# Front of a two-layer backbone kernel: tile norms moved ahead of the table transposes

## The chip, the cores and the metric

One Trainium2 chip; the same program runs on all 8 cores, each on its own part of the batch, and no core waits for another. The metric is the device time of one execution in microseconds, that of the slowest core. Three runs of the kernel before gave 1455.34, 1457.78 and 1458.06, median 1457.78.

## What is computed

Two trunk layers over 2048 tokens of 1024 channels on each core. Cut to what matters here:

```
pos:    xs = x_sample + grid_pos_embed(...)
layer:  mod = silu(cond) @ w_mod + b_mod;  shift, scale, gate = split(mod)
        h = rmsnorm(x, norm_g) * (1 + scale) + shift
        u, gate_a, q, k, v, gate_b, g_low, m_a, m_b = split(h @ w_in)
        y_a = S5(u):  h_t = A h_(t-1) + B u_t,  y = Re(C h) + D u  (both directions)
        y_a = gelu(y_a) * sigmoid(y_a @ w_glu + b_glu) * silu(gate_a)
        y_b = rmsnorm(GLA(q, k, v, g_low)) * silu(gate_b)
        merged = sigmoid(m_a) * (y_a @ w_pa) + sigmoid(m_b) * (y_b @ w_pb)
        x = x + gate * (merged @ w_o)
out:    rmsnorm(x, final_norm_g), final S5 and GLA states of the prompts
```

## The kernel before

Channels lie on the partitions: x comes as four tiles of 512 tokens (`XT`, 8 x 512 columns of f32), the normed and modulated input is `hT` (8 blocks of 2048, bf16).

**The front** of layer 0 (everything ahead of the U stage) runs through one list, `FRONT` (line 848), that TensorE, ScalarE and VectorE each walk in the same order, each doing its own share. Its items are: `m` (a product of silu(cond) with one block of w_mod, into one or two columns of PSUM bank 7, line 789), `x` (VectorE adds the position embedding to tile n, line 889), `n` (the norm of tile n: ScalarE's squares, line 820, TensorE's sum, line 825, ScalarE's Ln and Exp, lines 829 and 833, VectorE's scaling, line 837), `sq` and `rt` (the two halves of that norm), `mod` (VectorE adds up shift and scale), `h` (ScalarE writes tile n of hT, line 844), `D` (VectorE computes table BtT n of the S5 layer, six operations, lines 954 to 964), and `B` (table piece n: TensorE transposes BtT n in two halves of eight 128 x 128 blocks, line 1070, ScalarE copies each half into a staging buffer `stg`, line 1079, SyncE stores it to `tb_bt`, line 633).

Two staging buffers serve the B pieces in turn, so ScalarE's copy of half i of piece b waits for the landing of the store of half i of piece b-1. TensorE's transposes of piece b wait for ScalarE's copies of piece b-1. The first `NBF` pieces use PSUM banks 0 and 1, the later ones banks 6 and 7, which are free while the U stage uses banks 0 to 5. VectorE's table b waits for the transposes of piece b-2.

**The U stage** (`pe_u`, line 1135, matmuls at line 1150) makes u in 16 steps of 16 matmuls, ScalarE copies each step's bank (line 1181), then 64 transposes (line 1159) and their copies (line 1186) follow. It needs all of hT. Then come the **S5 input** (`pe_x`, 16 steps, line 1202), the **gates** (`pe_gates`: 32 steps of 8 matmuls, line 1322, ScalarE's Silu behind them at line 1292; then 16 steps at line 1334), and the **S5 output** (`pe_y`, lines 1362 and 1368). The lists `IN_U`, `IN_X` and `IN_G` (from line 435) say behind which step of these stages TensorE and ScalarE do a B piece or a Z piece; a Z piece (line 1098, copied at line 1108) makes a part of the convolution kernel from table GTc. VectorE computes eight GTc tables after its eight BtT tables, each from the third on after the Z piece and the store of the one two before, and then runs the S5 recurrence (lines 1242 to 1273), whose second pass waits for ScalarE's copies of the states (line 1287); these stand from gate step 31 on. Twelve more modulation products are done within the stages, at U steps 10 and 13, S5 input steps 3, 5, 9, 11 and 15 and gate steps 0, 4, 8, 12, 14, 16, 18, 20 and 22. They use PSUM bank 7 as well, so each first waits (`Z_BEFORE`) for ScalarE's copy of the last Z piece placed at or before it, or of B piece 7 where there is none.

**Weights** come through a ring of 7 buffers. GpSimd issues the loads in order (line 540), block i once block i-7 has been used for the last time. Blocks are 8 early modulation blocks, two of U, then gate and late modulation blocks mixed in order of use.

**SyncE** issues the rest in a hand-written order (`prog_sp`, line 2036 on): x tiles, the stores of piece 0, of K0 and of pieces 1 to 3, the store of `AA`, pieces 4 to 7 with the loads of `Bt` between them; then for each Z piece the store of GTc and of K, then the loads of GT and of `Tz` (line 707). ScalarE and VectorE write over the place of the early tables in the U stage, so both wait (`s5_space`, `small_end`) for the store of AA before their first write there.

Of the kernel before, what the change touches and what calls it, by code (L numbers as in the profile page):

```python
# [14 lines left out]
D = 1024  # L15
# [58 lines left out]
def build(known=None):  # L74
# [206 lines left out]

    def b_bank(l, b, i):
        return PSB[i] if (l, b < NBF) == (0, True) else PSB[6 + i]
    NBF = 4

    pang, pt1, pt2 = TAB[0].pos

# [55 lines left out]
    def hTs(kt, t0, n):  # L343
# [88 lines left out]

    IN_U = [{0: [("B", 5, 0), ("B", 5, 1)], 5: [("B", 6, 0), ("B", 6, 1)], 8: [("B", 7, 0), ("B", 7, 1)], 11: [("Z", 0, 0)], 12: [("Z", 0, 1)], 14: [("Z", 1, 0)], 15: [("Z", 1, 1)]},
            {4: [("Z", 2, 0)], 5: [("Z", 2, 1)], 8: [("Z", 3, 0)], 9: [("Z", 3, 1)], 12: [("Z", 4, 0)], 13: [("Z", 4, 1)], 15: [("Z", 5, 0)]}]
    IN_X = [{0: [("Z", 2, 0)], 1: [("Z", 2, 1)], 6: [("Z", 3, 0)], 7: [("Z", 3, 1)], 12: [("Z", 4, 0)], 13: [("Z", 4, 1)]},
            {0: [("Z", 5, 1)], 3: [("Z", 6, 0)], 4: [("Z", 6, 1)], 10: [("Z", 7, 0)], 11: [("Z", 7, 1)]}]
    IN_G = [{1: [("Z", 5, 0)], 2: [("Z", 5, 1)], 5: [("Z", 6, 0)], 6: [("Z", 6, 1)], 9: [("Z", 7, 0)], 10: [("Z", 7, 1)]}, {}]

    blocks = []

# [397 lines left out]
    def act_norm_out(l, tt, xt):  # L840
        act.wait_ge(s_mod, l, "gs")
        for c in range(8):
# [2 lines left out]
        s_hT.inc(ins, l, tt)  # L845


    FRONT = [("m", 0), ("m", 1), ("x", 0), ("D", 0), ("n", 0), ("B", 0), ("m", 2), ("x", 1), ("D", 1), ("n", 1), ("B", 1), ("m", 3), ("x", 2), ("D", 2), ("n", 2), ("B", 2),
             ("m", 4), ("m", 5), ("m", 6), ("m", 7), ("x", 3), ("mod", 0), ("D", 3), ("sq", 3), ("h", 0), ("rt", 3), ("B", 3), ("h", 1), ("h", 2), ("B", 4), ("h", 3), ("D", 4), ("D", 5), ("D", 6), ("D", 7)]

    def act_pos():
        s_posa.inc(act.on(act.i.activation(freq[:], pidx[:, 0:2], AF.Exp, scale=-math.log(10000.0) / 256.0), s_const, "pidx"), "freq")
# [205 lines left out]
    def pe_b(l, b, i):  # L1058
        d = b % 2
        pe.wait_ge(s_tv, l, "BtT", b)  # L1060
        if (l, b) == (0, NBF):
            pe.wait_ge(s_mod, 0, "gs")
# [72 lines left out]
    def pe_u(l):  # L1135
# [3 lines left out]
        else:  # L1139
            pe.wait_ge(s_tv, 0, "K0", 1)  # L1140
            pe.wait_ge(s_ta, 0, "stg", NBF - 1, 1)
            pe.wait_ge(s_nrt, 0, NTT - 1)
# [892 lines left out]
    def prog_sp():  # L2035
# [3 lines left out]
        sp_b(0, 0, 0)  # L2039
        sp_b(0, 0, 1)  # L2040
        sp_k0(0)
        for b in range(1, 4):
            for i in range(2):
                sp_b(0, b, i)
        sp_aa(0)
        for b in range(4, 8):
            for i in range(2):
                sp_b(0, b, i)
            if b == 4:
                sp_bt_in(0, 0)  # L2050
                sp_bt_in(0, 1)
            if b >= 5 and b % 2 == 1:
                sp_bt_in(0, b // 2)
# [220 lines left out]
```

## Time and profile before

| | us |
|---|---|
| median of three runs | 1457.78 |
| the profiled execution's own time | 1455.0 |
| span of its slowest core (4) | 1453.6 |
| spans of the eight cores | 1440.5 to 1453.6 |
| TensorE busy (slowest core) | 1122.8 (77%) |
| VectorE busy | 966.5 (66%) |
| ScalarE busy | 668.6 (46%) |
| chain that ended last | PE 51%, DVE 23%, ACT 12%, issue 7%, DMA 6% |

The span runs from the first to the last instruction of the slowest core; the execution's own time is 1.4 us more. The shares are means over stages that have different limits, and the edit touches only the first 240 us, so the rows below are from there. In timeline rows the numbers are start and duration in us, then engine, line, operation, output and input; the bracket says how long the engine stood idle before it and what released it.

### The profile page before, as it was taken

What the parts mean: (1) busy time and instruction counts of PE and PEld (TensorE: products, weight loads), DVE (VectorE), ACT (ScalarE), POOL (GpSimd) and SP (SyncE); (2) the same over time, 40 slices, a digit from 0 to 9 for tenths busy, and PEclk for the clock granted to TensorE, in tenths of its full rate; (3) what the DMA queues carried; (4) which work ended last, traced back from release to release, by engine and by line L of the source; (5) the groups of instructions that cost most, each with busy time, mean ns of one, the idle gap of its engine ahead of it and who ended that gap; (6) DMA issues with size and microseconds to landing.
All of it is one profiled execution on the core that took longest, in us unless ns stands there. A gap on an engine that the chain in (4) does not pass through costs nothing.

```text
span 1453.6 us, 21203 instructions; the slowest of 8 cores (1440.5 to 1453.6 us)
## 1 busy us (share of the span) xinstructions
PE 1122.8 (77%) x7550; PEld 628.8 (43%) x7648; DVE 966.5 (66%) x1421; ACT 668.6 (46%) x1150; POOL 129.0 (9%) x175
## 2 busy tenths in 40 slices
PE   0324898777976675898979698997877677999995
PEld 0214764335443454444434286444443455444442
DVE  5979779493544568899666785994555566435556
ACT  2347653163656665133315747364556564122242
POOL 2920011100000002000000000000000000000000
PEclk9756989888999655899999899998998755999998
DMA  9994699942120111546783955933120300369114
GB/s 168 196 142 140 145 168 165 144 87 66 26 30 16 34 36 31 91 66 102 174 188 105 178 181 135 98 68 93 26 30 15 52 27 22 59 115 217 16 58 174
DMA packets 181398, 141.09 MB, mean 97 GB/s; under 512 B 53744, under 2 KB 154672, under 8 KB 180272
## 3 DMA queue, kind: packets, MB, share of 16 engines
q1 hardware_dynamic: 94736, 98.74, 26.8%
q0 software_dynamic: 86560, 41.00, 24.0%
q8 instruction: 63, 1.03, 0.3%
q14 instruction: 39, 0.32, 0.1%
HBM read 136.96 MB, written 43.75 MB: 124 GB/s over the span
## 4 chain that ended last, share of the span: by engine, by line
PE 51%; DVE 23%; ACT 12%; issue 7%; DMA 6%; SPq 1%; another core or an unknown queue 0%; DVEq 0%; ACTq 0%; POOL 0%; POOLq 0%
PE ps L1873 8%; PE ps L1944 7%; PE ps L1875 5%; PE ps L1150 4%; PE ps L1471 4%; PE ps L1464 3%; PE ps L1322 3%; DMA wbf<-w_in 2%; DVE T L1242 2%; PE ps L1098 2%; PE ps L1409 2%; DVE T L1244 2%; DMA tb_bt<-stg 2%; ACT hT L844 2%; PE ps L1202 1%
## 5 line engine op out<-in xcount | busy, mean ns | idle before, releaser
L1873 PE MATMUL ps<-hT,wbf 128*128 128x512 bf16 x748 | 181.6, 382 | 12.3 <-DVE tAb L1914 9.0
L1895 ACT ACTIVATE sg<-ps 128x512 f32<-128x512 f32 x96 | 57.3, 597 | 190.0 <-PE ps L1875 184.8
L1322 PE MATMUL ps<-hT,wbf 128*128 128x512 bf16 x497 | 118.8, 397 | 5.6 <-DMA wbf<-w_in 4.4
L1944 PE MATMUL ps<-mg,wbf 128*128 128x512 bf16 x502 | 112.6, 383 | 8.3 <-DVE mg L1915 7.8
L1873 PEld LDWEIGHTS ps<-hT,wbf 128*128 128x128 bf16 x768 | 73.5, 98 | 103.0 <-issue 20.2
L540 POOL DMA_DIRECT2D wbf<-w_in x42 | 37.1, 886 | 682.5 <-PE ps L1875 258.2
L1914 DVE TENSOR_TENSOR tAb<-sg,ps 128x512 f32<-128x512 f32 x64 | 43.9, 687 | 60.2 <-ACT sg L1895 59.1
L1944 PEld LDWEIGHTS ps<-mg,wbf 128*128 128x128 bf16 x512 | 50.2, 98 | 69.9 <-issue 10.7
L1322 PEld LDWEIGHTS ps<-hT,wbf 128*128 128x128 bf16 x512 | 50.4, 101 | 67.9 <-issue 15.6
L1984 DVE SCALAR_TENSOR_TENSOR xo<-ps,gate_l,xo 128x512 f32<-128x512 f32 x64 | 46.7, 747 | 43.9 <-PE ps L1944 42.4
L1150 PE MATMUL ps<-wbf,hT 128*128 128x256 bf16 x512 | 62.6, 283 | 16.9 <-ACT hT L1999 9.8
L1875 PE MATMUL ps<-ya,wbf 128*128 128x512 bf16 x250 | 65.2, 402 | 11.1 <-DVE yb L1789 9.4
L1572 DVE TENSOR_TENSOR_SCAN CS<-maskc,LSP 128x512 f32<-128x512 bf16 x32 | 37.4, 1212 | 49.5 <-ACT LSP L1538 49.5
L1464 PE MATMUL ps<-hT,wbf 128*128 128x512 bf16 x240 | 67.8, 429 | 3.0 <-issue 2.8
L1471 PE MATMUL ps<-wbf,hT 128*128 128x256 bf16 x512 | 62.0, 275 | 10.4 <-ACT VT L1540 10.4
L825 PE MATMUL ps<-sq,onesD 128*128 128x512 bf16 x91 | 28.5, 456 | 52.4 <-ACT sq L820 46.4
L1150 PEld LDWEIGHTS ps<-wbf,hT 128*128 128x128 bf16 x512 | 57.5, 146 | 20.8 <-issue 19.2
L1875 PE MATMUL ps<-yb,wbf 128*128 128x512 bf16 x254 | 65.7, 381 | 0.2
L2005 ACT ACTIVATE sq<-xo 128x512 bf16<-128x512 f32 x64 | 38.1, 622 | 49.8 <-DVE xo L1984 49.5
L1471 PEld LDWEIGHTS ps<-wbf,hT 128*128 128x128 bf16 x512 | 48.6, 98 | 21.7 <-issue 13.6
L1579 DVE TENSOR_TENSOR QE<-ps,LSP 128x512 bf16<-128x512 f32 x32 | 20.8, 691 | 54.9 <-ACT LSP L1544 54.9
L1611 PE MATMUL ps<-VT,KET 128*64 128x128 bf16 x256 | 23.8, 274 | 42.2 <-DVE Tst L1637 34.1
(262 smaller groups left out, 2291.3 us busy)
## 6 DMA issues: line engine op xcount, KB each, us to landing
wbf<-w_in POOLq DMA_DIRECT2D x32, 512.0 KB, 8.2
wbf<-w_mod POOLq DMA_DIRECT2D x24, 512.0 KB, 17.1
xt<-x SPq DMA_DIRECT2D x4, 2048.0 KB, 45.3
tb_bt<-stg SPq DMA_DIRECT2D x32, 256.0 KB, 2.8
Bt<-tb_bt SPq DMA_DIRECT2D x8, 1024.0 KB, 6.9
GT<-tb_gt SPq DMA_DIRECT2D x16, 512.0 KB, 5.2
xo<-x SPq DMA_DIRECT2D x4, 2048.0 KB, 17.1
xs_scr<-xo SPq DMA_DIRECT2D x4, 2048.0 KB, 11.7
```

Source lines behind the costliest of these rows:

```text
L1150: mm = pe.i.matmul(PS[s % 6][:, wb * 256:(wb + 1) * 256], V(hT, 8 * T, kt * T + s, [[16, 128]]), wv[wb][:, kt, :], start=(kt == 0), stop=( ...
L1322: mm = pe.i.matmul(PS[q % 6][:], wv[:, kt, (oc % 2) * 128:(oc % 2 + 1) * 128], hTs(kt, tt * 512, 512), start=(kt == 0), stop=(kt == 7))
L1464: mm = pe.i.matmul(PS[bank][:], wv[:, kt, :], hTs(kt, tt * 512, 512), start=(kt == 0), stop=(kt == 7))
L1471: mm = pe.i.matmul(PS[5][:, ni * 256:(ni + 1) * 256], hTs(kt, (n + ni) * 128, 128), wv[:, kt, :], start=(kt == 0), stop=(kt == 7))
L1572: s_lgv.inc(v.tensor_tensor_scan(ci, maskc[:], li, 0.0, ALU.mult, ALU.add), l, c, d, tt, "cs")
L1873: pe.i.matmul(b1[:], wm[:, kt, oc2 * 128:(oc2 + 1) * 128], hTs(kt, tt * 512, 512), start=(kt == 0), stop=(kt == 7))
L1875: mm = pe.i.matmul(b2[:], wp[:, kt, oc2 * 128:(oc2 + 1) * 128], src[:, kt * T + tt * 512: kt * T + (tt + 1) * 512], start=(kt == 0), stop= ...
L1895: s_ma.inc(act.i.activation(SG[q % 2][:], PS[(q % 2) * 2][:], AF.Sigmoid), l, part, b, oc2, tt)
L1914: s_mv.inc(dve.on(dve.i.tensor_tensor(tAb[:], SG[q % 2][:], ps2[:], ALU.mult), s_ma, l, part, b, oc2, tt), l, part, b, oc2, tt)
L1944: mm = pe.i.matmul(PS[q % 6][:], wv[oc // 2][:, kt, (oc % 2) * 128:(oc % 2 + 1) * 128], mg[:, kt * T + tt * 512: kt * T + (tt + 1) * 512], ...
L1984: s_wov.inc(dve.on(dve.i.scalar_tensor_tensor(xs, PS[q % 6][:], gate_l[:, oc:oc + 1], xs, ALU.mult, ALU.add), s_wom, l, tt, oc), l, tt, oc)
L2005: s_nsq.inc(act.i.activation(sq1[:, c * 512:(c + 1) * 512], XO[tt][:, c * 512:(c + 1) * 512], AF.Square), l + 1, tt, c)
```

## The change

In `FRONT`, pieces B3 and B4 leave the list, B1 stands behind the norm of tile 2 and B2 behind the last block of hT. The position adds of tiles 2 and 3 follow one another, tables 2 and 3 come later, and the four h items stand together. `NBF` falls from 4 to 2. In `IN_U`, pieces 3 to 7 stand behind U steps 0, 1, 4, 7 and 10 (before: 5 to 7 behind 0, 5 and 8), Z pieces move two places later in layer 0 throughout. On SyncE the store of AA comes after piece 2 instead of piece 3. Layer 1 is untouched.

```diff
-    NBF = 4
+    NBF = 2
...
-    IN_U = [{0: [("B", 5, 0), ("B", 5, 1)], 5: [("B", 6, 0), ("B", 6, 1)], 8: [("B", 7, 0), ("B", 7, 1)], 11: [("Z", 0, 0)], 12: [("Z", 0, 1)], 14: [("Z", 1, 0)], 15: [("Z", 1, 1)]},
+    IN_U = [{0: [("B", 3, 0), ("B", 3, 1)], 1: [("B", 4, 0), ("B", 4, 1)], 4: [("B", 5, 0), ("B", 5, 1)], 7: [("B", 6, 0), ("B", 6, 1)], 10: [("B", 7, 0), ("B", 7, 1)], 13: [("Z", 0, 0)], 14: [("Z", 0, 1)]},
...
-    IN_X = [{0: [("Z", 2, 0)], 1: [("Z", 2, 1)], 6: [("Z", 3, 0)], 7: [("Z", 3, 1)], 12: [("Z", 4, 0)], 13: [("Z", 4, 1)]},
+    IN_X = [{0: [("Z", 1, 0)], 1: [("Z", 1, 1)], 6: [("Z", 2, 0)], 7: [("Z", 2, 1)], 12: [("Z", 3, 0)], 13: [("Z", 3, 1)]},
...
-    IN_G = [{1: [("Z", 5, 0)], 2: [("Z", 5, 1)], 5: [("Z", 6, 0)], 6: [("Z", 6, 1)], 9: [("Z", 7, 0)], 10: [("Z", 7, 1)]}, {}]
+    IN_G = [{1: [("Z", 4, 0)], 2: [("Z", 4, 1)], 5: [("Z", 5, 0)], 6: [("Z", 5, 1)], 9: [("Z", 6, 0)], 10: [("Z", 6, 1)], 13: [("Z", 7, 0)], 14: [("Z", 7, 1)]}, {}]
...
-    FRONT = [("m", 0), ("m", 1), ("x", 0), ("D", 0), ("n", 0), ("B", 0), ("m", 2), ("x", 1), ("D", 1), ("n", 1), ("B", 1), ("m", 3), ("x", 2), ("D", 2), ("n", 2), ("B", 2),
-             ("m", 4), ("m", 5), ("m", 6), ("m", 7), ("x", 3), ("mod", 0), ("D", 3), ("sq", 3), ("h", 0), ("rt", 3), ("B", 3), ("h", 1), ("h", 2), ("B", 4), ("h", 3), ("D", 4), ("D", 5), ("D", 6), ("D", 7)]
+    FRONT = [("m", 0), ("m", 1), ("x", 0), ("D", 0), ("n", 0), ("B", 0), ("m", 2), ("x", 1), ("D", 1), ("n", 1), ("m", 3), ("x", 2), ("x", 3), ("D", 2), ("n", 2), ("B", 1),
+             ("m", 4), ("m", 5), ("m", 6), ("m", 7), ("sq", 3), ("mod", 0), ("h", 0), ("rt", 3), ("h", 1), ("h", 2), ("h", 3), ("B", 2), ("D", 3), ("D", 4), ("D", 5), ("D", 6), ("D", 7)]
...
-        for b in range(1, 4):
+        for b in range(1, 3):
             for i in range(2):
                 sp_b(0, b, i)
         sp_aa(0)
-        for b in range(4, 8):
+        for b in range(3, 8):
```

## Rows read from the trace of the kernel before

**Rows 1.** The view of the cores: span and mean granted clock.
```profile
core 4: 1453.6 us, clock 0.866
...
core 6: 1442.9 us, clock 0.867
```

**Rows 2.** The chain of waits over the front, core 4: start, us, what.
```profile
53.64 27.64 DMA tb_bt<-stg
```

**Rows 3.** The timeline of ScalarE over the front, core 4.
```profile
77.10 1.07 ACT L1079 COPY stg<-ps 128x512 bf16<-128x512 bf16 x2 [10.91 <-DMA tb_bt<-stg]
...
82.32 3.63 ACT L820 ACTIVATE sq<-xt 128x4096 bf16<-128x4096 f32 x1
...
125.83 5.76 ACT L844 ACTIVATE hT<-xt,modv,gs 128x512 bf16<-128x512 f32 x8
```

**Rows 4.** The same timeline on core 6.
```profile
70.77 1.07 ACT L1079 COPY stg<-ps 128x512 bf16<-128x512 bf16 x2 [3.51 <-DMA tb_bt<-stg]
```

**Rows 5.** The timeline of VectorE over the front, core 4.
```profile
70.66 4.49 DVE L889 TENSOR_TENSOR xt<-xt,pet 128x2048 f32<-128x2048 f32 x2
...
91.20 4.49 DVE L837 TENSOR_TENSOR xt<-xt,rstd 128x2048 f32<-128x2048 f32 x2 [8.85 <-ACT rstd L833]
...
122.67 1.23 DVE L954 TENSOR_TENSOR g<-apwk,bbar 128x1024 f32<-128x1024 f32 x1 [0.17 <-DVE BtT L964]
```

**Rows 6.** The timeline of TensorE over the U stage, core 4.
```profile
131.73 3.50 PE L1150 MATMUL ps<-wbf,hT 128*128 128x256 bf16 x16 [7.11 <-ACT hT L844]
...
135.96 8.90 PE L1150 MATMUL ps<-wbf,hT 128*128 128x256 bf16 x80
144.70 1.06 PE L1070 MATMUL ps<-ident_b,BtT 128*128 128x128 bf16 x16
...
157.51 0.98 PE L1098 MATMUL ps<-GTp,bbk 64*16 64x240 bf16 x8
...
169.06 3.75 PE L1159 MATMUL ps<-ident_b,bufB 128*128 128x128 bf16 x64
```

**Rows 7.** The chain of waits over the gate stage, core 4.
```profile
240.72 31.77 DMA wbf<-w_in
```

**Rows 8.** The timeline of TensorE, last gate weights and S5 output, core 4.
```profile
272.89 4.43 PE L1322 MATMUL ps<-hT,wbf 128*128 128x512 bf16 x10 [4.37 <-DMA wbf<-w_in]
...
330.94 1.01 PE L1362 MATMUL ps<-Tz,Ut 128*128 128x256 bf16 x4 [13.78 <-ACT Eb L1287]
```

**Rows 9.** The timeline of VectorE, first and second pass of the recurrence, core 4.
```profile
219.87 0.43 DVE L1231 COPY AAx<-AAs 128x512 f32<-128x512 f32 x1
...
291.27 0.69 DVE L1273 TENSOR_TENSOR E<-T,T 128x512 f32<-128x512 f32 x1 [18.22 <-ACT Eb L1287]
```

**Rows 10.** DMA issues at 23.04 (x) and 38.17, core 4: KB, us to landing.
```profile
xt<-x SPq DMA_DIRECT2D x1, 2048.0 KB, 49.6
wbf<-w_mod POOLq DMA_DIRECT2D x1, 512.0 KB, 48.1
```

**Rows 11.** The timeline of TensorE on core 6: U stage, last gate weights, S5 output.
```profile
125.75 3.61 PE L1150 MATMUL ps<-wbf,hT 128*128 128x256 bf16 x16 [7.11 <-ACT hT L844]
...
259.35 15.66 PE L1322 MATMUL ps<-hT,wbf 128*128 128x512 bf16 x64 [3.17 <-DMA wbf<-w_in]
...
316.50 1.01 PE L1362 MATMUL ps<-Tz,Ut 128*128 128x256 bf16 x4 [13.86 <-ACT Eb L1287]
```

**Rows 12.** DMA issues of the table stores, core 4: from 76, then from 110.
```profile
tb_bt<-stg SPq DMA_DIRECT2D x2, 256.0 KB, 12.3
...
tb_bt<-stg SPq DMA_DIRECT2D x4, 256.0 KB, 2.7
```

**Rows 13.** The timeline of SyncE's queue in the gate stage, core 4.
```profile
236.98 25.79 SPq L707 DMA_DIRECT2D Tz<-tb_k  x8
```

**Rows 14.** The timeline of GpSimd's weight issues, core 4.
```profile
221.94 0.88 POOL L540 DMA_DIRECT2D wbf<-w_in  x1 [17.54 <-PE ps L1322]
```

**Rows 15.** The same timeline on core 6.
```profile
215.60 0.88 POOL L540 DMA_DIRECT2D wbf<-w_in  x1 [17.54 <-PE ps L1322]
```

## The prediction

> **What bounds the kernel now.** I read the cores first: the slowest, core 4, spans 1453.6 us and core 6 spans 1442.9 [rows 1]. The time is that of the slowest core, so for each step it matters on which cores it acts. Next I read the chain of waits of core 4 over the front (all before the U stage). It runs through one store: the first table piece, issued at 49.2, takes 27.64 us to land behind the x loads [rows 2]. The timeline of ScalarE shows who pays: it waits 10.91 us for that landing before the copies of piece 1, and starts the squares of tile 2 only at 82.32, after the second half of piece 1 [rows 3]. On core 6 the same wait is 3.51 us [rows 4]. VectorE had tile 2 ready at 70.66 + 4.49 = 75.15 [rows 5]. After that, ScalarE's copies of pieces 3 and 4 (twice the 1.07 us of a half piece) stand between the blocks of hT, which ends at 125.83 + 5.76 = 131.6 [rows 3]; TensorE starts the U stage at 131.73 [rows 6].
>
> The second thing to see lies later. In the gate stage the chain sits 31.77 us in one weight load [rows 7]. TensorE gets its last gate weights at 272.89, and the S5 output matmuls start at 330.94 [rows 8], 58.05 later. VectorE's chain stands 18.22 us, to 291.27, waiting for a copy that ScalarE makes only after those gates [rows 9]. So VectorE has slack there and the weight queue has none. A shorter front is worth what it brings forward of that queue.
>
> **The front, tile norms first.** Core 4, step by step; an estimated time is marked by "about".
> Up to tile 1 nothing moves. Tile 2's position add ends at 75.15. Piece 1 no longer stands ahead of its squares, so they start at about 75.2, 7.1 us earlier. From squares to the start of the scaling on VectorE takes 91.20 - 82.32 = 8.9 us [rows 3, 5], so the factor is there at about 84.1. VectorE now does tile 3's add first (its data landed at 23.04 + 49.6 = 72.6 [rows 10], so no wait), to 79.6, then table 2. A table is six operations of 1.23 us, 7.4 us in all [rows 5]: to 87.0. The scaling of tile 2, 4.49 us, ends at about 91.4, and the modulation vector follows at 91.7; its last weight block landed at 38.17 + 48.1 = 86.3 [rows 10], in time. ScalarE meanwhile: factor to 84.1, piece 1 (its store waits were over at 77.1 and 81.4 [rows 3], so now they cost nothing), squares of tile 3 from 86.2 to 89.8. Then h of tile 0 from 91.7 to 97.4, factor 3 in 1.4 us, and three tiles of h at 5.7 us: end at about 115.9, against 131.6. **The front gains 15.7 us on core 4.** On core 6, where the wait was short, h would also end near 116.5; its U stage started at 125.75 [rows 11], so it gains 9.
>
> **The U stage.** Before: 131.73 to 169.06, 37.3 us [rows 6], with three pieces (B), four Z pieces and two small products for modulation. Five steps lie between 135.96 and 144.70, so one costs 1.75 us, the first 3.5; a B pair costs 0.9 and a Z 0.92, their rows less some overlap. After: five B pairs and two Z. In pure work that is +1.8 - 1.85, nothing. New are waits. Two pieces follow in steps 0 and 1: TensorE writes piece 4 into the banks that ScalarE has yet to empty of piece 3, and ScalarE's first copy of U has a new cover to wait for. SyncE now issues the store of AA after the stores of piece 2, at about 118.2, and ScalarE waits for it (it lies ahead of U's buffer): about 121. Then ScalarE copies U step 0 (0.6) and piece 3 (2.05): to 123.7, TensorE's piece 4 ends at 124.2 where it could have ended at 122.75: 1.45 us. Piece 7's table is the second: VectorE's tables 3 to 7 start at 103.3 after the last scaling. Table 5 waits for piece 3's transposes at 120.1, and 6 and 7 follow at 7.5 us: ready at about 142.65, TensorE stands 0.9 us. Third, the modulation product at step 10 waits for the copies of piece 7, which now precede it directly: 1.7 us. Fourth, the one at step 13 waits for the copy of the Z piece just ahead of it: 1.3. Last, step 15 has no Z behind it to hide its last copy: 0.6. Sum 5.9. **End at 115.9 + 37.3 + 5.9 = 159.1, against 169.06: 9.9 left** on core 4, and about 3 on core 6. The stores in this stretch landed in 2.7 us [rows 12]; that keeps each copy's wait short. Where weights loaded beside them they took 12.3 [rows 12]: the upper bound, a rival below.
>
> **The S5 input and gate stages.** Each Z piece comes two pieces later in the schedule. The input stage holds six as before. The gates hold eight in place of six: +1.85 us. The product at gate step 14 now follows Z 7 directly and waits for its copy: +1.2. Core 4 is then 6.9 us ahead at step 15. The tables for Z follow VectorE: the last BtT ends 2.2 us earlier than before, and from there on each table waits for a Z and a store; the last ends at about 217.8 instead of 219.8 [rows 9]. Each is ready before its Z in the new place, by 5 us or more. So SyncE's load of Tz, which follows Z 7 and began at 237.0 [rows 13], moves by only 1 to 3 us.
>
> **The weight queue** decides. The run of six blocks up to the second gb block starts when the first gate weights are used up: 221.94 on core 4 [rows 14]. That lies before the wait at step 14, so it moves by the full 9.9, to 212.0. The run took 272.89 - 221.94 = 51 us, 8.5 a block. Kept at 51, the last lands at 263. But three blocks now run before Tz starts, and the other three are issued from 232.1 on (before, the last of them at 240.72 [rows 7]), after step 15; at 8.5 us each, and some 1.5 more for the first, the last lands at 259. At the 7.3 us a block of core 6, from 215.60 to 259.35 [rows 11, 15], it would be 255. I take 259, with ends 253 and 263. VectorE's floor: tables end 217.8, its first pass takes 53.2, so it stands ready at 271.0 while the copy it waits for comes at 259 + 17.2 = 276; not the bound. **The S5 output starts at 259 + 58 = 317**, against 330.94 on core 4 and 316.50 on core 6 [rows 8, 11].
>
> What the rows show is above: 8.5 us a block, most of them beside Tz. The Trainium skill, in DMA: Bandwidth & Descriptors, Queues, rings and completion order, says that each engine takes turns between the queues at packet size; by that rule blocks ahead of Tz run fast and those beside it slow whatever their issue order, which is what I summed; without it the 51 us would simply be kept, 4 us worse.
>
> **The sum.** From the S5 output to the end core 4 needs 1453.6 - 330.94 = 1122.7 us and core 6 needs 1126.4 [rows 1, 8, 11]. Nothing behind is edited. All cores now start level, as the long store wait that set them apart is off the path, so the slowest is one that needs the longer rest: 317 + 1126.4 = 1443.4. That is 10.2 less than 1453.6. Core 4 itself would gain 14; core 6 nothing. The profiled execution took 1455.0, 1.4 more than its span, and becomes 1444.8. It lies 2.8 below the median of three, 1457.8; against that median, **1447.6**.
>
> **Rivals.**
> (a) The queue runs freely ahead of Tz and the last block lands near 253 or earlier. VectorE's floor of 271 then comes close, and the S5 output starts near 311: gain 14 to 17, 1441 to 1444. For: three blocks have 20 us to themselves. Against: the other three can't be issued before step 15, beside Tz.
> (b) Level cores load at once. The weight run costs more on all, the gain falls to 0 to 6, 1452 to 1458. For: before, the cores reached this stage up to 8 us apart, and core 6 with its early start had the shortest run. Against: the slowest core had 51 us already with others ahead of it. The Trainium skill (HBM Reference, Specifications) says that two cores of a pair share the bandwidth of their memory. By that rule starting level costs something here; no run so far shows how much.
> (c) The edit does not shorten the front (x of tile 3 late, or the modulation's weights): h would end where it did, and the time stays within 0.2%. Against: landings at 72.6 and 86.3 [rows 10].
> (d) Slower: the chain piece, store, landing, next copy, next piece in the U stage. From piece 3 to 7 it runs four times, each landing + 1.1 us. At 2.7 it is hidden; at 12.3 piece 7 comes at 172 instead of 143.5, U ends 28 us later, at 187, which is 18 us behind the kernel before: about 1475. It decides from a landing of 8 us on. Against: weights for this stretch are issued at about 87, as mod products 4 to 7 end, and have landed before 110.
>
> **How the numbers follow.** Forecast, gain 6 to 14: 0.56. (a) 0.11. (b) 0.18, half of it a gain above 0.2%. (c) 0.06, and (d) with other losses 0.09. About 0.2% (2.9 us) is what a measurement of this kernel can tell from no change. Faster: 0.56 + 0.11 + 0.09 = 0.76; same: 0.09 + 0.06 = 0.15; slower 0.09. The range reaches from 1441, the far end of (a), to 1456, through most of (b); it leaves out (c), part of (b) and (d).
>
> **What would show it.** ScalarE's squares of tile 2 at 75 and no wait for a tb_bt store ahead of them; last hT at 116; U stage from 116 to 159 with waits of 1 to 2 us at pieces 4 and 7 and the products of steps 10 and 13; the last gb block between 253 and 262; S5 output at 317 on all cores within some 5 us. I am wrong if the landings in the U stage exceed 5 us, if the last gb block lands after 265, or if the rest behind the S5 output changes by more than 4 us.

## The result, and the profile after

The changed kernel takes 1467.79 us (median of 20 runs) where the kernel before took 1460.12 in the same session: a ratio of 1.0055, 95% interval 1.0037 to 1.0073. The ratios in this document compare only executions in which no die showed a lower granted clock and a longer time than the other. The changed kernel is slower by some 8 us; the forecast was a gain of 10, 1447.6, and the range to 1456 missed it. The profiled execution took 1468.12 us, and its slowest core is now core 1. The view of the cores, changed kernel:

```profile
core 1: 1467.1 us, clock 0.859
...
core 4: 1448.9 us, clock 0.868
```

Core 4, the slowest before [rows 1], even became 4.7 us shorter; so one core's gain says little, and I go by the mean of the eight profiled cores as well. Every entry below is the start of a stage on TensorE, in us; "last gb block" is the second of the two gb weight blocks.

| start of | before, mean of 8 | after, mean of 8 | after, core 1 | forecast |
|---|---|---|---|---|
| U stage | 128.3 | 116.3 | 116.0 | 115.9 |
| transposes behind U | 166.1 | 170.1 | 172.3 | 159.1 |
| last gb block in use | 267.2 | 275.6 | 279.5 | 259 |
| S5 output | 324.8 | 333.1 | 337.7 | 317 |

**The front** came out as forecast, to about 1 us. The timeline of ScalarE on core 4, changed kernel, beside [rows 3]:

```profile
75.66 3.62 ACT L820 ACTIVATE sq<-xt 128x4096 bf16<-128x4096 f32 x1 [9.05 <-DVE xt L889]
...
92.13 5.75 ACT L844 ACTIVATE hT<-xt,modv,gs 128x512 bf16<-128x512 f32 x8 [2.32 <-DVE gs L805]
...
99.13 17.01 ACT L844 ACTIVATE hT<-xt,modv,gs 128x512 bf16<-128x512 f32 x24
```

The squares begin 6.7 us sooner, released by VectorE and by no store, and hT ends at 116.1. All eight cores start U between 116.0 and 117.0.

**The U stage** ate all of it: 53.8 us in the mean in place of 37.8. The timeline of TensorE on core 1, changed kernel:

```profile
115.97 3.61 PE L1150 MATMUL ps<-wbf,hT 128*128 128x256 bf16 x16 [21.32 <-ACT hT L844]
...
124.92 0.61 PE L1070 MATMUL ps<-ident_b,BtT 128*128 128x128 bf16 x8 [1.78 <-ACT stg L1079]
...
138.63 5.41 PE L1150 MATMUL ps<-wbf,hT 128*128 128x256 bf16 x48
...
155.02 0.57 PE L789 MATMUL ps<-scond,wbf 128*128 128x1 bf16 x16 [8.94 <-ACT stg L1079]
155.45 7.11 PE L1150 MATMUL ps<-wbf,hT 128*128 128x256 bf16 x48
...
164.71 0.54 PE L789 MATMUL ps<-scond,wbf 128*128 128x1 bf16 x16 [1.24 <-ACT Kp L1108]
...
172.26 3.73 PE L1159 MATMUL ps<-ident_b,bufB 128*128 128x128 bf16 x64 [0.77 <-ACT bufB L1181]
```

One row stands out: the modulation product behind step 10 waits 8.94 us (5.72 on core 4) for ScalarE's copies of piece 7. What ScalarE waits for, in its own timeline on core 1:

```profile
143.28 2.05 ACT L1079 COPY stg<-ps 128x512 bf16<-128x512 bf16 x4 [4.76 <-DMA tb_bt<-stg]
...
152.83 2.05 ACT L1079 COPY stg<-ps 128x512 bf16<-128x512 bf16 x4 [6.02 <-DMA tb_bt<-stg]
```

These are the copies of pieces 6 and 7, held by the stores of pieces 5 and 6. Where the stores stand, on SyncE's queue of core 1, changed kernel (the four of the last row are those of pieces 6 and 7):

```profile
124.85 5.37 SPq L633 DMA_DIRECT2D tb_bt<-stg  x4
130.42 1.14 SPq L663 DMA_DIRECT2D Bt<-tb_bt  x2
133.67 3.46 SPq L633 DMA_DIRECT2D tb_bt<-stg  x2
144.17 0.33 SPq L663 DMA_DIRECT2D Bt<-tb_bt  x1
144.59 10.72 SPq L633 DMA_DIRECT2D tb_bt<-stg  x4
```

Two loads of Bt, 1 MB each, go out 3.2 us ahead of piece 5's stores, and a third just ahead of piece 6's. The DMA issues of core 1, from 133 to 136 and from 144 to 146:

```profile
tb_bt<-stg SPq DMA_DIRECT2D x2, 256.0 KB, 9.0
...
Bt<-tb_bt SPq DMA_DIRECT2D x1, 1024.0 KB, 7.6
tb_bt<-stg SPq DMA_DIRECT2D x2, 256.0 KB, 8.2
```

The stores of piece 5 land after 9.0 us and those of piece 6 after 8.2, where they took 2.7 before [rows 12]. The loads stood in the same order before, but there the pair was issued 10.3 us ahead of the next store and had landed. SyncE's queue of core 1, kernel before:

```profile
120.74 1.20 SPq L663 DMA_DIRECT2D Bt<-tb_bt  x2
131.07 1.35 SPq L633 DMA_DIRECT2D tb_bt<-stg  x2
```

Bringing the pieces closer together took that distance away. Behind the stall TensorE is slow for a while. TensorE on core 4, changed kernel:

```profile
140.54 5.41 PE L1150 MATMUL ps<-wbf,hT 128*128 128x256 bf16 x48
...
152.57 0.56 PE L789 MATMUL ps<-scond,wbf 128*128 128x1 bf16 x16 [5.72 <-ACT stg L1079]
153.00 7.70 PE L1150 MATMUL ps<-wbf,hT 128*128 128x256 bf16 x48
```

And windows of core 4, ahead of the stall and behind it (length, busy us of PE, PEld, DVE, ACT and POOL, then the granted clock, the DMA share and GB/s):

```profile
140.00:147.00 7.00, 6.85 (x77) 6.66 (x74) 6.55 (x6) 4.05 (x8) 0.00 (x0) 1.00 0.72 186
153.00:160.00 7.00, 7.00 (x50) 6.02 (x47) 5.18 (x5) 1.17 (x2) 0.00 (x0) 0.67 0.77 194
```

A mean granted clock of 0.67 means that part of these 7 us ran at half the speed (1.2 in place of 2.4 GHz): 48 matmuls took 7.70 us there and 5.41 ahead of the stall.

**From U to the last weights** another 4.5 us went: 105.6 us in the mean, 101.1 before. GpSimd's issues, SyncE's queue and TensorE on core 1, changed kernel, one fence each:

```profile
224.20 0.88 POOL L540 DMA_DIRECT2D wbf<-w_in  x1 [17.54 <-PE ps L1322]
...
246.30 1.78 POOL L540 DMA_DIRECT2D wbf<-w_in  x2
```

```profile
244.82 26.12 SPq L707 DMA_DIRECT2D Tz<-tb_k  x8
```

```profile
279.45 16.82 PE L1322 MATMUL ps<-hT,wbf 128*128 128x512 bf16 x64 [4.57 <-DMA wbf<-w_in]
...
337.67 1.01 PE L1362 MATMUL ps<-Tz,Ut 128*128 128x256 bf16 x4 [13.78 <-ACT Eb L1287]
```

The blocks that the forecast let run ahead of Tz did not bring the last one forward: the run from 224.2 took 55.3 us. From the last block to the S5 output are 58.2 us (58 forecast), and behind that core 1 needs 1129.4, 3.0 more than the forecast took.

### The profile page after: what moved, and what is told of

It reads as the page before. It is cut to its first block, busy times and chain, and to the rows that moved or that the text cites. A ratio compares the mean times of both kernels' runs of the same rounds, so it can differ in the third digit from the quotient of the medians.

```text
span 1467.1 us, 21301 instructions; the slowest of 8 cores (1448.9 to 1467.1 us)
## 1 busy us (share of the span) xinstructions
PE 1148.2 (78%) x7648; PEld 631.1 (43%) x7648; DVE 966.3 (66%) x1421; ACT 668.4 (46%) x1150; POOL 130.2 (9%) x175
## 4 chain that ended last, share of the span: by engine, by line
PE 51%; DVE 21%; ACT 11%; DMA 9%; issue 6%; SPq 1%; DVEq 0%; ACTq 0%; POOL 0%; POOLq 0%
PE ps L1873 8%; PE ps L1944 7%; PE ps L1875 5%; PE ps L1471 4%; PE ps L1464 4%; DMA xt<-x 3%; PE ps L1322 3%; PE ps L1150 3%; DMA wbf<-w_in 2%; PE ps L1098 2%; DVE T L1242 2%; PE ps L1409 2%; DVE T L1244 2%; DMA tb_bt<-stg 2%; PE ps L1202 1%
## 5 line engine op out<-in xcount | busy, mean ns | idle before, releaser
L1873 PE MATMUL ps<-hT,wbf 128*128 128x512 bf16 x768 | 183.2, 382 | 10.0 <-DVE tAb L1914 8.7
L1322 PE MATMUL ps<-hT,wbf 128*128 128x512 bf16 x512 | 120.5, 395 | 4.6 <-DMA wbf<-w_in 4.6
L1873 PEld LDWEIGHTS ps<-hT,wbf 128*128 128x128 bf16 x768 | 73.6, 98 | 102.2 <-issue 19.7
L1464 PE MATMUL ps<-hT,wbf 128*128 128x512 bf16 x256 | 73.0, 436 | 0.0
L1334 PE MATMUL ps<-hT,wbf 128*128 128x512 bf16 x256 | 55.6, 379 | 0.0
```

What stands on the lines that cost most here:

```text
L1322: mm = pe.i.matmul(PS[q % 6][:], wv[:, kt, (oc % 2) * 128:(oc % 2 + 1) * 128], hTs(kt, tt * 512, 512), start=(kt == 0), stop=(kt == 7))
L1334: mm = pe.i.matmul(PS[q % 6][:], wv[:, kt, (k // 4 % 2) * 128:(k // 4 % 2 + 1) * 128], hTs(kt, k % 4 * 512, 512), start=(kt == 0), stop=(k ...
L1464: mm = pe.i.matmul(PS[bank][:], wv[:, kt, :], hTs(kt, tt * 512, 512), start=(kt == 0), stop=(kt == 7))
L1873: pe.i.matmul(b1[:], wm[:, kt, oc2 * 128:(oc2 + 1) * 128], hTs(kt, tt * 512, 512), start=(kt == 0), stop=(kt == 7))
```

## The experiments

The table holds the mean of the eight profiled cores, in us, and the ratio to the kernel before, run beside each. "Input" is the S5 input stage, "gates" the time from the first gate to the last gb block. The kernels are explained below; e8_tz_late is not in the table, because its S5 output has to wait for Tz and its time says nothing.

| kernel | U ends | input | gates | S5 output | ratio, 95% interval |
|---|---|---|---|---|---|
| before | 166.1 | 25.3 | 68.1 | 324.8 | 1 |
| after | 170.1 | 25.0 | 73.3 | 333.1 | 1.0055, 1.0037 to 1.0073 |
| e0_split | 171.5 | 25.8 | 73.6 | 335.7 | 1.0069, 1.0052 to 1.0086 |
| e1_mods_later | 165.5 | 24.8 | 74.3 | 329.3 | 1.0051, 1.0031 to 1.0071 |
| e2_bt_last | 164.4 | 27.5 | 74.1 | 330.8 | 1.0046, 1.0030 to 1.0063 |
| e3_both | 158.2 | 30.2 | 73.4 | 326.9 | 1.0032, 1.0013 to 1.0051 |
| e4_z_later | 164.6 | 27.2 | 74.3 | 330.9 | 1.0037, 1.0018 to 1.0056 |
| e4b_z_later | 165.2 | 26.4 | 74.0 | 330.2 | 1.0048, 1.0011 to 1.0085 |
| e5_z_gates | 171.9 | 30.2 | 68.1 | 334.6 | 1.0078, 1.0057 to 1.0099 |
| e6_bt0_first | 158.1 | 28.9 | 73.7 | 325.8 | 1.0012, 0.9994 to 1.0029 |
| e7_all | 157.5 | 34.0 | 69.7 | 326.0 | 1.0017, 0.9996 to 1.0038 |
| e10_bt_spread | 157.3 | 33.4 | 70.6 | 326.0 | 1.0038, 1.0017 to 1.0060 |
| e11_bt_spread_z | 157.8 | 29.5 | 74.9 | 327.1 | 1.0033, 1.0013 to 1.0053 |
| e12_front_part | 166.8 | 24.3 | 68.5 | 324.8 | 1.0011, 0.9987 to 1.0034 |
| e13_front_part_bt | 160.9 | 27.1 | 69.5 | 322.4 | 0.9977, 0.9948 to 1.0005 |
| e13_again | 160.6 | 27.7 | 70.0 | 323.5 | 0.9968, 0.9943 to 0.9994 |
| e14_bt3_later | 160.7 | 26.4 | 70.5 | 322.6 | 0.9986, 0.9953 to 1.0020 |

### The U stage

The yardstick, e0_split. Moving the Bt loads puts several of them in flight at once, so each gets a semaphore of its own:

```diff
-    s_tin = stream("tab_in", 16)
+    s_tin = [stream("tab_in_%d" % i, 16) for i in range(4)]
...
-            pe.wait_ge(s_tin, l, j // 4)
+            pe.wait_ge(s_tin[j // 4], l, j // 4)
```

> The changed kernel again, with one edit that should cost nothing: the four loads of Bt each have a semaphore of their own in place of one for all four. Every kernel of this study that moves those loads has it too, so this one is their yardstick. All theories: ratio to the kernel before between 1.003 and 1.008, U stage 116 to about 170, last gb block near 276 as the mean of the cores, S5 output near 333. If it came out elsewhere, the single semaphore would itself be part of the loss.

It came out at 1.0069, inside the bounds; its interval overlaps that of the changed kernel, so the semaphores are no large part of anything.

The modulation products later, e1_mods_later:

```diff
-    MODS_AT = dict(zip([("u", s) for s in (10, 13)] + ...
+    MODS_AT = dict(zip([("u", s) for s in (12, 15)] + ...
```

> The changed kernel (with the four semaphores), and the two small modulation products of the U stage at steps 12 and 15 in place of 10 and 13. Theory 1 (TensorE reaches the product of step 10 and stands there until ScalarE has copied piece 7, which itself waits for the store of piece 5): the product at 12 has two more steps of U, some 3.5 us, between itself and the copy, so of the 5.72 us (core 4) and 8.94 us (core 1) that were waited there about 3.5 go, and of the 1.2 us at step 13 about 1 may come back at step 15. U ends at 166 to 167 in the mean of the cores in place of 170, and the kernel takes 1.00 to 1.003 of the time before. Theory 2 (the loss of the U stage is shared bandwidth, loads of weights and level cores): the U stage stays at 170 within 1 us, and the ratio at 1.005.

U ends at 165.5, 6.0 us sooner than in e0_split and 4.6 sooner than in the changed kernel, against which the S5 output gains 3.8. The ratio is 1.0051, above the 1.003 expected, and its interval overlaps theirs, so the gain shows in the stages and is not clear of noise in the measured time.

The Bt loads behind all piece stores, e2_bt_last:

```diff
-            if b == 4:
-                sp_bt_in(0, 0)
-                sp_bt_in(0, 1)
-            if b >= 5 and b % 2 == 1:
-                sp_bt_in(0, b // 2)
+        for jq in range(4):
+            sp_bt_in(0, jq)
```

> The changed kernel (with the four semaphores), and the four loads of Bt issued by SyncE behind the stores of all eight pieces instead of between them. Theory 1 (these loads, 1 MB each, stand on SyncE's queue and in the DMA engines between the stores that ScalarE's next copies wait for): the stores of pieces 5 and 6 land in 2.7 to 3.5 us in place of 6.6 to 9.0, ScalarE's waits ahead of the copies of pieces 6 and 7 (1.96 + 3.80 us on core 4, 4.76 + 6.02 on core 1) go to under 1 us each, the product at step 10 waits 1.7 in place of 5.7 to 8.9, and U ends at 160 to 162 in the mean of the cores in place of 170. The Bt loads then begin near 155 and the S5 input stage must still find them landed; if it does, the last gb block comes 6 to 8 us sooner and the ratio is 0.997 to 1.001. Theory 2 (level cores and their HBM share slow these stores): the landings stay above 6 us, and U at 168 or later. Theory 3 (the gate stage eats whatever comes early, as its weight queue is what decides): U ends early, but the last gb block stays within 3 us of 276, ratio 1.004 to 1.006.

U ends at 164.4, 7.1 sooner. And both edits, e3_both:

> Both edits: modulation products at steps 12 and 15, and the loads of Bt behind all piece stores. Theory 1: with landings near 2.7 us the product at step 10 cost only 1.7 us, so the second edit adds 1 to 2 us to the first; U ends at 158.5 to 160.5, ratio 0.996 to 1.000. Theory 2: no more than the first edit or the second alone, U at 166 or later, ratio 1.003 or more. Theory 3: U near 159 but the gates give it back, ratio 1.003 or more.

U ends at 158.2, 13.4 sooner than in e0_split and within 1 us of the forecast's 159.1. TensorE on core 1 of that kernel, with nothing longer than 2 us left, and its table stores from 124 to 148:

```profile
144.90 3.67 PE L1150 MATMUL ps<-wbf,hT 128*128 128x256 bf16 x32
148.41 0.54 PE L789 MATMUL ps<-scond,wbf 128*128 128x1 bf16 x16
...
157.97 3.73 PE L1159 MATMUL ps<-ident_b,bufB 128*128 128x128 bf16 x64 [0.39 <-ACT bufB L1181]
```

```profile
tb_bt<-stg SPq DMA_DIRECT2D x10, 256.0 KB, 2.8
```

All eight cores start U within 1 us of each other here, and the stores of core 1 still land in 2.8 us. So theory 1 holds for this stage and theory 2, shared bandwidth of level cores, falls. The bounds for e2 alone (160 to 162) were too hopeful: on core 1 of e2 the product at step 10 still waits 1.9 us, as the forecast had it, and piece 4 waits 3.1 behind the landing of AA.

### The Z pieces and the gates

Only the later Z pieces, put into the kernel before. e4_z_later has the four semaphores, e4b_z_later the old one:

```diff
-    IN_G = [{1: [("Z", 5, 0)], 2: [("Z", 5, 1)], 5: [("Z", 6, 0)], ... 9: [("Z", 7, 0)], 10: [("Z", 7, 1)]}, {}]
+    IN_G = [{1: [("Z", 4, 0)], 2: [("Z", 4, 1)], ... 13: [("Z", 7, 0)], 14: [("Z", 7, 1)]}, {}]
```

> The kernel before (with the four semaphores), with one part of the change: Z pieces one or two pieces later, as in the changed kernel (Z 0 in the U stage, Z 1 to 3 in the S5 input stage, Z 4 to 7 in the gates), front and B pieces untouched. Theory 1: two more Z pieces in the gates (1.85 us) and a modulation product at gate step 14 behind the copy of Z 7 (1.2 us) delay the issue of the last four weight blocks by 3 to 3.5 us against the start of the gates, while the last gb block lands some 31 us after that issue whatever the kernel; the U stage is 1.9 us shorter for its missing Z pieces. Net 1.5 to 2 us later, S5 output near 326.5 in the mean of the cores in place of 324.8, ratio 1.0005 to 1.0025. Theory 3 (the gates lose because everything arrives level or early, not because of Z): first gates to last gb block stays at 68 us, ratio 0.998 to 1.000.

> The kernel before with the later Z pieces, and now with the one semaphore of the kernel before for all four Bt loads. In the run with four semaphores the gates behaved as theory 1 has it (first gate to last gb block 74.3 us in place of 68.1), but four of the eight cores also lost 4 to 7 us in the S5 input stage, three of them with a gap of 1.2 to 3.8 us ahead of its step 12 in which TensorE waited for nothing the profile shows. If that gap comes with the four semaphores, it is absent here, the S5 input stage takes 25 us on all cores, and S5 output begins near 328.5 in the mean, ratio 1.001 to 1.003. If it comes from the Z pieces, it is here too, and the ratio stays at 1.003 to 1.005. In both cases the gates take 73 to 75 us.

Both kernels are slower than before, by 0.37 and 0.48%, and both gate stages take 74 us in place of 68.1. This part of the change alone puts the S5 output 6.2 and 5.5 us later, about two thirds of the 8.3 us of the whole change, and the intervals of its ratios overlap that of the whole change. Of the 6 us in the gates, 3.8 stand ahead of the issue of the last blocks (42.2 us after the first gate; 38.4 before) and some 2 behind it. Tz follows Z 7, which stands four gate steps later: it begins 40.3 us after the first gate in e4_z_later and 33.5 in the kernel before, in the mean, and the last block is in use 34 to 35 us after that in both. No run moves Tz and the issues apart from each other with Tz in its place, so the two shares stay an account of the times. The rest is in the input stage, 1 to 2 us; the semaphores are not its cause, since it is there with the old one too (see the last section).

The reverse, the Z pieces of the gates at their old places in the changed kernel, e5_z_gates:

```diff
-    IN_X = [{... 12: [("Z", 3, 0)], 13: [("Z", 3, 1)]},
+    IN_X = [{... 10: [("Z", 3, 0)], 12: [("Z", 3, 1)], 13: [("Z", 4, 0)], 14: [("Z", 4, 1)]},
```

> The changed kernel (with the four semaphores), with the Z pieces of the gates where the kernel before has them (Z 5 to 7 at steps 1 to 10); Z 4 goes to steps 13 and 14 of the S5 input stage and Z 3 to steps 10 and 12. Theory 1: U stage unchanged, 116 to 170; the S5 input stage is 1.8 us longer; the last four weight blocks are issued 36.5 us after the first gate in place of 40, and the last gb block lands about 69 us after the first gate in place of 73.5. Net 2 to 3 us less, ratio 1.002 to 1.004. Theory 3: it stays at 73 us, ratio 1.005 to 1.007.

The gates fall to 68.1 as expected, 5.5 us less. The total does not: the input stage takes 4.4 us more, and the ratio is 1.0078, outside the 1.002 to 1.004. Of the 4.4, some 1.8 are the work of one more Z piece, as expected. The waits for table GTp, 1.5 to 2.5 us on three cores, are 0.7 in the mean of the eight, and the waits for ScalarE's copies of the Z pieces grow by 0.8. The rest is not taken apart. TensorE on core 2 of that kernel:

```profile
204.89 0.98 PE L1098 MATMUL ps<-GTp,bbk 64*16 64x240 bf16 x8 [2.49 <-DVE GTp L962]
```

Why the last block lands some 31 us after its issue: in e8_tz_late the load of Tz goes out behind the stores of sgs.

```diff
-            sp_tz_in(l)
+            if l == 1:
+                sp_tz_in(l)
             sp_sg_out(l)
+            if l == 0:
+                sp_tz_in(l)
```

> The changed kernel with SyncE's load of Tz (3 MB in 8 transfers, begun within 2 us of the issue of the last weight blocks in every kernel so far) moved behind the stores of sgs; S5 output then has to wait for it, so the time of this kernel says nothing, only its weight queue does. Question: why does the last gb block land 29 to 32 us after its issue in all kernels, whatever the start of the gates. If Tz shares the DMA engines with it (theory 1), the last block lands some 12 to 18 us after its issue; if the blocks are slow by themselves (8.5 us each, four blocks and what is left of the ones before), it stays at 28 us or more.

GpSimd's issues and TensorE on core 1 of that kernel:

```profile
239.90 1.78 POOL L540 DMA_DIRECT2D wbf<-w_in  x2
```

```profile
255.16 13.97 PE L1322 MATMUL ps<-hT,wbf 128*128 128x512 bf16 x64 [0.94 <-DMA wbf<-w_in]
```

From issue to use are 15.3 us here and 33.2 in the changed kernel. In the mean of the cores the block lands 16.5 us after its issue, against 31.2. Tz, which begins up to 7 us ahead of this issue in the other kernels, makes up the difference. From the start of Tz the last block needed 33 to 36 us in the mean of every kernel that had Tz in its place.

### Why an early U stage does not come out as time

With U ended at 158, 8 us sooner than in the kernel before, the S5 output still begins at 326.9, 2 us later than there. First the first Bt load alone ahead of the stores of piece 2, in the queue's idle time, e6_bt0_first:

```diff
+        sp_bt_in(0, 0)
         for i in range(2):
             sp_b(0, 2, i)
...
-        for jq in range(4):
+        for jq in range(1, 4):
```

> The kernel with both edits (modulation products at 12 and 15, Bt loads behind all piece stores), but the first of the four Bt loads issued ahead of the stores of piece 2, where SyncE's queue stands idle. In the kernel with both edits U ended at 158.2, but the S5 input stage took 30.2 us in place of 25.3, since 4 MB of Bt and the table stores crowd into 147 to 165. Theory 1: with 3 MB there, the input stage takes 27 to 29 us, U still ends near 158, gates start at 192.5 to 194.5 in the mean, ratio 0.999 to 1.002. Theory 2 (eight level cores share a fixed rate, so moving one load gains nothing): input stage stays at 30, or the U stage loses what it gains, ratio 1.002 to 1.004.

U ends as before, and the input stage and the S5 output are 1.4 and 1.0 us better, as expected, and no more. Then with the AA store one place sooner and the Z places of e5, e7_all:

> All repairs at once: modulation products at U steps 12 and 15, the first Bt load ahead of the stores of piece 2 and the others behind all piece stores, the store of AA one place earlier still (AA is written by 73 us, and ScalarE's first copy of U waited 5.4 us for its store), and the Z pieces of the gates as in the kernel before. Theory 1, term by term: U stage 116.3 to 155 or 156 (2 to 3 us less than with both edits, for AA), S5 input 28 to 30 (one more Z piece), gates begin at 191 to 193, last gb block 68 to 70 us later at 260 to 262, S5 output near 318 to 320 in the mean, ratio 0.995 to 0.998: faster than both kernels. Theory 3 (the weight queue gives back whatever comes early): last gb block 73 us after the first gate or more, S5 output at 322 or later, ratio 0.999 to 1.002.

This missed: U ends at 157.5 and not at 155 or 156, the input stage takes 34.0 us in place of 28 to 30, and the ratio is 1.0017. The second Bt load spread too, e10_bt_spread, and the same with the Z places of the changed kernel, e11_bt_spread_z:

> All repairs as in the earlier kernel with all of them, but the Bt loads spread: the first ahead of the stores of piece 2, the second (1 MB, not 2) behind the stores of piece 4, the last two behind all piece stores. The earlier one had U at 157.5 and the gates at 69.7 us, but lost it in the S5 input stage, 34.0 us, where VectorE's third G table began at 168.3 after waiting 10.1 us for a table store that landed 17 us after its issue, behind 3 MB of Bt. Theory 1: with 2 MB there the store lands near 162, the tables follow 4 to 6 us sooner, the input stage takes 29 to 31 us, gates from 194 to 196, last gb block near 264, S5 output near 322 in the mean, ratio 0.997 to 1.000. Theory 3: the DMA engines are full from 147 on whatever the order, the input stage stays at 33 to 34 us, ratio 1.001 to 1.003.

> The same with the Z pieces as in the changed kernel (Z 4 to 7 in the gates). Theory 1: U ends at 157 to 158, the input stage takes 26 to 28 us since its Z pieces have more time, gates from 191, the last gb block 73.5 us later, near 265, S5 output near 322.5: ratio 0.998 to 1.001. It tells whether the Z placement costs anything in the sum once tables and Bt loads are in time. Theory 3: as the kernel with the first load alone moved, S5 output near 326, ratio 1.001.

Both missed as well. One of two things pays in each kernel: with the old Z places in the gates the input stage (33 to 34 us), with the new ones the gates (74 to 75). VectorE of core 4 in e3_both shows one thing that the early U stage runs into, the store of the first GTc table behind 4 MB of Bt:

```profile
168.16 1.22 DVE L954 TENSOR_TENSOR g<-apwk,Cck 128x1024 f32<-128x1024 f32 x1 [9.42 <-DMA tb_gt<-GTp]
```

VectorE begins its GTc tables at 143 to 144 us, in the kernel before between 139 and 147: the shorter front does not move that chain forward. In the input stage TensorE then waits for GTp, 2.3 us in the mean of the cores in e3_both, 2.7 in e7_all, 1.2 in e10_bt_spread. In e11_bt_spread_z it never waits for a table there; what stands in its place is a gap in which TensorE waits for nothing, 2.8 us in the mean (see the last section). Core 2 of that kernel:

```profile
187.51 1.47 PE L1202 MATMUL ps<-Ut,Bt 128*64 128x128 bf16 x16 [4.12 <-issue]
```

So late tables are one cause of the long input stage, and not the only one. The last kernels therefore keep the Z pieces where they were and shorten the front less. Pieces 2 and 3 are copied in the front, pieces 4 to 7 in the U stage, U starts at 120.7, e12_front_part:

```diff
-    IN_U = [{0: [("B", 5, 0), ("B", 5, 1)], 5: [("B", 6, 0), ("B", 6, 1)], 8: [("B", 7, 0), ("B", 7, 1)], 11: [("Z", 0, 0)], ...
+    IN_U = [{0: [("B", 4, 0), ("B", 4, 1)], 3: [("B", 5, 0), ("B", 5, 1)], 6: [("B", 6, 0), ("B", 6, 1)], 9: [("B", 7, 0), ("B", 7, 1)], 12: [("Z", 0, 0)], ...
-             ... ("sq", 3), ("h", 0), ("rt", 3), ("B", 3), ("h", 1), ("h", 2), ("B", 4), ("h", 3), ("D", 4), ...
+             ... ("h", 0), ("rt", 3), ("B", 2), ("h", 1), ("h", 2), ("D", 3), ("h", 3), ("B", 3), ("D", 4), ...
```

> The change without its later Z pieces: all tile norms ahead of pieces 1 to 3 as in the changed kernel, but pieces 2 and 3 still copied in the front (piece 2 ahead of the blocks of h of tiles 1 to 3, piece 3 behind them), pieces 4 to 7 at U steps 0, 3, 6, 9, the U stage's modulation products at 11 and 14, Z 0 and Z 1 still in the U stage (12, 13, 15), the others where the kernel before has them; the store of AA behind those of piece 1. One semaphore for Bt as before. Theory 1: U begins at 120 on all cores and must end no earlier than VectorE's second G table (158.7) allows for Z 1, at 163 to 166 with the Bt loads still between the stores; input stage 25 to 27, gates 68, last gb block at 264 to 266, S5 output near 322 to 324 in the mean and level, so the slowest core gains most: ratio 0.996 to 0.999. Theory 4 (VectorE's table chain and the stores between its tables pace everything to Tz, and they begin at 137 to 145 whatever the front does): S5 output stays at 325 to 327 in the mean as in all repaired kernels, ratio 0.999 to 1.003.

Theory 4 comes closest: level starts at 120.7, U ends at 166.8 (the modulation product still waits 2.3 to 6.9 us with the Bt loads between the stores), S5 output at 324.8, and no difference in time that can be measured. It is also the control for the Z pieces: at their old places the input stage takes 24.3 and the gates 68.5 us, with eight level cores. The same with the Bt loads spread, e13_front_part_bt and again e13_again:

```diff
         sp_aa(0)
+        for i in range(2):
+            sp_b(0, 2, i)
+        sp_bt_in(0, 0)
+        for b in range(3, 8):
...
             if b == 4:
-                sp_bt_in(0, 0)
                 sp_bt_in(0, 1)
...
+        for jq in range(2, 4):
+            sp_bt_in(0, jq)
```

> The same with the Bt loads spread and four semaphores: the first behind the stores of piece 2, the second behind those of piece 4, the last two behind all. Theory 1: 3 to 5 us off the U stage against the kernel without this, U ends at 160 to 162 and S5 output near 320, ratio 0.994 to 0.998. Theory 4: S5 output at 325 to 327 again, ratio 0.999 to 1.003, and the chance that TensorE meets the gap without a wait near step 12 of the input stage is no smaller.

> The kernel with the shorter front, the old Z places and the Bt loads spread, once more and unchanged, since its interval reached from 0.9948 to 1.0005 and touched 1. Theory 1: ratio 0.996 to 0.999 again, upper end below 1. If it comes out at 0.999 to 1.002, no version of this change has been shown to beat the kernel before.

The ratios are 0.9977 and 0.9968; the first interval reaches 1.0005, the second lies below 1. U ends 6 us sooner than in e12, and 1 to 2 of them are left at the S5 output. This version beats both kernels, by 3 to 5 us against the kernel before, close to the least that these runs can tell. Last, the fourth Bt load behind the first table's store, e14_bt3_later:

> The same kernel, with the fourth Bt load behind the stores of the first G table and of K 0 instead of ahead of them, and Z 2 at steps 1 and 2 of the input stage in place of 0 and 1. Theory 1 (the second G table buffer comes free when the first table's store lands, and that store stands behind 2 MB of Bt): VectorE's third G table begins 3 to 5 us sooner, the waits of up to 2.2 us for GTp at the start of the input stage go, the input stage takes 25 to 26 us in place of 27.1, S5 output 320 to 322 in the mean, ratio 0.995 to 0.998. Theory 4: the DMA engines are full there in any order; the input stage stays at 27, S5 output at 322 to 323, ratio 0.997 to 0.999.

VectorE's third table, core 0 of e13_again and then of e14_bt3_later:

```profile
162.75 1.23 DVE L954 TENSOR_TENSOR g<-apwk,Cck 128x1024 f32<-128x1024 f32 x1 [7.02 <-DMA tb_gt<-GTp]
```

```profile
155.96 1.23 DVE L954 TENSOR_TENSOR g<-apwk,Cck 128x1024 f32<-128x1024 f32 x1 [0.24 <-DMA tb_gt<-GTp]
```

The wait is gone and the table 6.8 us sooner, but the input stage shrinks by 1.3 us only and the ratio, 0.9986, can't be told from that of e13. Taking the table's wait away is therefore not what the total was waiting for.

## Why the prediction was wrong, point by point

- **Front**: right to about 1 us on every core. Rival (c) is out. One reading was off without effect: the row of 27.64 us begins at 53.64 and is the wait for the piece's second half.
- **U stage, the term of 5.9 us of waits**: this is the step that failed first. It measured 15.2 on core 4 (168.8 - 116.3 - 37.3), 15.9 in the mean. Right were the product at 13 (1.23 against 1.3) and the last bank (0.77 against 0.6). Piece 4 came out too small (2.43 + 0.37 against 1.45, as AA's store took 4.8 us to land), and the 0.9 at piece 7 did not occur on core 4. Wrong was "1.7" at the product of step 10: it waited 5.72 us on core 4 and 8.94 on core 1. The reason given, "the stores in this stretch landed in 2.7 us; that keeps each copy's wait short", read a duration from a stretch in which the Bt loads had room, and never asked where the edit puts them: here the stores were moved up to loads of 2 MB. Missing as a term was also the lower clock behind the stall, 2.3 us on core 4 (7.70 - 5.41) and 1.7 behind piece 4 (7.08 - 5.41).
- **Rival (d)** named the true chain, piece, store, landing, next copy, and its point of decision, a landing of 8 us; core 1 shows 9.0. It got 0.09 because its "against" looked at weights only. Its size was too large (28 us), since only the stores of pieces 5 and 6 were slow.
- **Gates**: the +3.05 us for two Z pieces and the product at 14 were about right up to the last issue (41.9 - 38.4 = 3.5). **The weight queue step failed**: three blocks that run ahead of Tz were to bring the last landing to 47 us after the first issue; it came 53.8 after it in the mean (48.5 before). The last block landed 31.2 us after its issue although three blocks had gone ahead of Tz, and 16.5 after it without Tz beside it, so the time is set by its issue and by Tz. The forecast let Tz move by only 1 to 3 us; it began 3.9 us later on core 4 and 9.9 later in the mean. By the Trainium skill (DMA: Bandwidth & Descriptors, Queues, rings and completion order) the engines take turns between queues packet by packet. The 16.5 against 31.2 us agree with that for the blocks beside Tz. That the blocks issued earlier would shorten the run of the last ones was my conclusion from it, and the 53.8 us speak against it.
- **Rival (b)**, level cores: with all cores level and the old Z places the gates took 68.5 us (e12) against 68.1, and the stores in U 2.8 us (core 1 of e3). No cost of it is seen.
- **VectorE's tables**, forecast to end at 217.8, 2 us sooner: wrong. On core 4 the last GTc table only began at 218.6; before, the tables had ended at 219.9 [rows 9]. The fourth table waited 8.97 us for Z 1, which the change had put into the input stage. VectorE on core 4, changed kernel:

```profile
182.52 1.23 DVE L954 TENSOR_TENSOR g<-apwk,Cck 128x1024 f32<-128x1024 f32 x1 [8.97 <-PE ps L1098]
```

- **The rest** behind the S5 output: 3.0 us more on the slowest core, within the 4 allowed.

Put together, in means: the front gave 12.0 us, the U stage took 15.9 and the stretch from there to the last block 4.5, and 8.3 us are missing at the S5 output, close to the 7.7 between the measured medians. For U, both the Bt loads and the place of the modulation product are shown as causes; for the gates the Z pieces are, while the 2 us that they cost behind the last issue are not taken apart further. Against the changed kernel e3 ends U 12 us sooner, and only 6 of them are left at the S5 output. This loss has more than one cause, and how much each takes stays open.

## What to carry to other kernels

When an edit brings small stores closer together, list what else the same queue issues between them and how far apart they stood: a landing time read from the old trace holds only for the old distances. A stage that ends sooner is worth what the next shared resource lets through; here the load of Tz beside the last weights is shown to be one, while VectorE's table chain, whose start did not move forward, and the gaps of the last section are argued from rows. A front shortened by 7 to 12 us was worth 3 to 5 at best. Work pushed "one stage later" lands in a stage with a limit of its own, and has to be priced there: the later Z pieces alone cost about two thirds of what the whole change lost.

## What was not expected of the hardware

TensorE stood still for up to 4.7 us without waiting for anything, in the input stage ahead of its step 12, on some cores of most kernels with later Z pieces or spread Bt loads. In the profiles of the kernel before, of the changed kernel, of e1 and of e12 no core shows it there. TensorE on core 2 of e8_tz_late, then on its core 1, which has no such gap:

```profile
196.66 0.55 PE L789 MATMUL ps<-scond,wbf 128*128 128x1 bf16 x16
201.87 1.47 PE L1202 MATMUL ps<-Ut,Bt 128*64 128x128 bf16 x16 [4.66 <-issue]
```

```profile
192.17 0.55 PE L789 MATMUL ps<-scond,wbf 128*128 128x1 bf16 x16
192.65 0.89 PE L1202 MATMUL ps<-Ut,Bt 128*64 128x128 bf16 x16
```

In the kernels that place eight matmuls of Z 3 ahead of it (e5, e7, e10) the gap stands in the middle of the modulation product before step 12, nine matmuls sooner: it keeps to a place in the program, counted in instructions. The DMA queues show one transfer of 16 KB for instructions inside the gap on core 2 (window 199 to 200); on core 1 it came at 189 to 190, ahead of that place in the program:

```profile
q8 instruction: 1, 0.02, 5.9%
```

```profile
q8 instruction: 1, 0.02, 5.7%
```

A possible reading is that TensorE ran out of instructions while the DMA engines were full; it is not shown, as no run tested it and the rows do not say which engine these instructions were for. The gap costs more than itself. Windows of core 2 in the gap and behind it:

```profile
196.70:201.80 5.10, 0.51 (x17) 0.42 (x16) 5.00 (x5) 0.65 (x2) 1.00 (x2) 0.69 1.15 205
202.00:210.00 8.00, 8.00 (x78) 6.05 (x78) 1.96 (x3) 3.56 (x7) 0.00 (x0) 0.50 1.01 115
```

The granted clock is 0.50 behind it, the lower level of 1.2 GHz, and a step of 16 matmuls takes 1.47 us where core 1 takes 0.89. That input stage took 33.0 us on core 2, and 24.6 on core 1.
